# Token-major expert queries, spread over the step, in a two-layer hybrid decoder on one core

## The diff under test

- The query products change sides: the tokens are the stationary operand and 512 columns of the weights stream. A product of 8 such instructions gives two heads, token-major; ScalarE copies it out, TensorE turns it in four 128x128 pieces, and ScalarE copies those to `qT`. There are 4 such products per step in place of 8.
- The query weights come in 8 loads of 4 row chunks x 512 columns, where they came in 8 loads of 2 row chunks x 1024 columns. The first load of each product is given back to the ring after its fourth instruction, the second at the product's end. Before, four loads were held until the last head that used them was done.
- In ticks of the step: heads 0 and 1 take ticks 201 to 208, and the other three products one instruction every two ticks, up to tick 262. Before, heads 0 to 3 took ticks 193 to 208 and heads 4 to 7 ticks 242 to 257, at four instructions a tick.
- The gate products go from 3 instructions in 4 ticks to 2 in 3, which moves the output product from ticks 177 to 184 to ticks 185 to 192.
- Key scores and the top-16 search of a head come 8 ticks later, as does its softmax (9 ticks). The second step's mixer loses its head start of 10 ticks. The copy of the last block's normed tokens into PSUM comes 8 ticks later.
- The two small loads of the norm gains go from the SyncE queue to ScalarE's, and ScalarE runs one Sqrt ahead of the final norm.

```diff
@@ -64,7 +64,8 @@
 AUX_STEP = ("J0", "J1", "forget", "J2", "Z", "J3", "J5", "J4", "cmp_raw", "cmp_hidden", "cmp_kv",
-            "cmp_scores", "cmp_pT", "cmp_out", "foxT", "dilT", "nsaT", "mT0", "mT1", "h2T0", "h2T1")
+            "cmp_scores", "cmp_pT", "cmp_out", "foxT", "dilT", "nsaT", "mT0", "mT1", "h2T0", "h2T1",
+            "q0", "q1", "q2", "q3")
@@ -81,7 +82,7 @@
 J_SMALL, J_GATE, J_OUT, J_Q = 0, 6, 22, 24
-JOBS = 32
+JOBS = 28
 BY_ACT = [j < J_GATE or j >= J_Q or (j < J_OUT and (j - J_GATE) % 4 < 2) for j in range(JOBS)]
@@ -102,8 +103,8 @@
 TICKS = 256
-KEYS_AT = 16
-HP_FROM = TOPK * PH * (STEPS - 1) + 4
+KEYS_AT = 24
+HP_FROM = TOPK * PH * (STEPS - 1) + 8
@@ -140,7 +141,7 @@
     for i in range(4):
-        gate.append(spread(16, t, 3, 4))
+        gate.append(spread(16, t, 2, 3))
         if i == 0:
@@ -152,8 +153,9 @@
     out["x"] = out["out"][-1] + 1
-    q = spread(64, out["x"] + 8, 4, 1) + spread(64, 242, 4, 1)
-    out["q"] = [q[16 * h:16 * h + 16] for h in range(PH)]
+    t = out["x"] + 8
+    out["q"] = [spread(8, t, 1, 1)] + [spread(8, u, 1, 2) for u in (t + 10, t + 28, t + 46)]
+    out["turn"] = [q[7] + 2 for q in out["q"]]
     return out
@@ -164,16 +166,16 @@
 T_NORM2 = TK["x"] + 2
-FIRST = TK["q"][0][15] + 1 - TICKS
-SECOND = TK["q"][1][15] + 1 - TICKS
-EARLY = 10
-assert TK["out"][-1] < T_NORM2 and T_NORM2 + 5 < TK["q"][0][0] and TK["q"][0][15] < TICKS - 64 + KEYS_AT
-assert TK["q"][3][15] < 242 and TK["q"][7][15] < TICKS + TK["gain1"] - EARLY
+FIRST = TK["turn"][0] + 2 - TICKS
+SECOND = FIRST + 3
+assert TK["turn"][3] + 1 < TICKS + TK["gain1"]
+assert TK["out"][-1] < T_NORM2 and T_NORM2 + 5 < TK["q"][0][0] and TK["turn"][0] + 1 < TICKS - 64 + KEYS_AT
+assert TK["turn"][1] + 1 < TICKS + KEYS_AT
 assert H0 + HP * (HEADS - 1) + 10 <= TK["mT"]
 def first_tick(s):
-    return TICKS * (s - 1) - (EARLY if s == 1 else 0)
+    return TICKS * (s - 1)
@@ -221,6 +223,7 @@
         merged = proj[:, C_DV:C_DV + D]
+        nq = merged.rearrange("p (a c) -> p a c", a=2)
         value = sb("value", [P, NB, 768])
@@ -403,11 +406,14 @@
             USED_BEFORE[n] = n_used
-            n_used += c is not None and c % 4 < 3
+            n_used += (n - L_Q) % 2 == 0 if n >= L_Q else c is not None and c % 4 < 3
         USES = n_used
             return wring[:, n % WSLOTS, :]
+
+        def quad_of(s, n):
+            return slot(LOADS * s + n)[:, 0:2048].rearrange("p (k c) -> p k c", k=4)
@@ -435,8 +441,10 @@
                 eng.wait_ge(aux_full, AUX[s]["cmp_raw"] + 1)
+            elif (n - L_Q) % 2 == 0:
+                eng.wait_ge(w_used, USES * s + USED_BEFORE[n] + 1)
             else:
-                eng.wait_ge(pmm_full, JOBS * s + J_Q + 4 * ((n - L_Q) // 4) + 4)
+                eng.wait_ge(pmm_full, JOBS * s + J_Q + (n - L_Q) // 2 + 1)
@@ -497,8 +505,6 @@
                 sp.dma_start(ident[:, :], c_ident).then_inc(s_ident, 16)
-                sp.dma_start(rawg[:, :], gains[0].rearrange("(k c) -> k c", c=P)).then_inc(n_landed, 16)
-                sp.dma_start(rawg2[:, :], norm2_g[0].rearrange("(k c) -> k c", c=P)).then_inc(n_landed, 16)
                 for s in range(STEPS):
@@ -530,8 +536,10 @@
                     sp.dma_start(gain, norm2_g[l].partition_broadcast(P)).then_inc(g_landed, 16)
-                    for c in range(2):
-                        chunk(s, L_Q + 4 * c, peer_w_q, c * D)
+                    for q in range(8):
+                        load(s, L_Q + q, quad_of(s, L_Q + q),
+                             peer_w_q[l].rearrange("(k p) c -> p k c", p=P)[:, 4 * (q % 2):4 * (q % 2) + 4,
+                                                                           512 * (q // 2):512 * (q // 2) + 512])
                 sp.wait_ge(h_done, 2 * STEPS)
@@ -769,6 +777,10 @@
+                    def turned_queries(q):
+                        pe.wait_ge(pmm_act, act_jobs(JOBS * s + J_Q + q))
+                        turn(f"q{q}", [nq[:, q % 2, c * P:(c + 1) * P] for c in range(4)])
+
                     yield TK["gain1"]
@@ -817,27 +829,27 @@
                     turn("h2T1", [x[:, b, k * P:(k + 1) * P] for k in range(4, 8)])
-                    for hd in range(PH):
-                        for a in range(PK):
-                            for k in range(KC):
-                                n = 8 * a + k
-                                yield TK["q"][hd][n]
-                                j = J_Q + hd
-                                if n == 0:
-                                    if hd == 0:
-                                        pe.wait_ge(aux_done, aux["h2T1"] + 1)
-                                    pmm_free(pe, s, j)
-                                w = pair_of(s, L_Q + 4 * (hd // 4) + k // 2)
-                                if hd % 4 == 0 and a == 0 and k % 2 == 0:
-                                    landed(pe, s, L_Q + hd + k // 2)
-                                c = (hd % 4) * 256 + a * P
-                                last = mmul(pmm[:, j % 2, a * P:(a + 1) * P], w[:, k % 2, c:c + P], hT[:, k, :],
-                                            start=(k == 0), stop=(k == KC - 1))
+                    for q in range(4):
+                        j = J_Q + q
+                        for k in range(KC):
+                            yield TK["q"][q][k]
+                            if k == 0:
+                                if q == 0:
+                                    pe.wait_ge(aux_done, aux["h2T1"] + 1)
+                                pmm_free(pe, s, j)
+                            if k % 4 == 0:
+                                landed(pe, s, L_Q + 2 * q + k // 4)
+                            last = mmul(pmm[:, j % 2, :], hT[:, k, :], quad_of(s, L_Q + 2 * q + k // 4)[:, k % 4, :],
+                                        start=(k == 0), stop=(k == KC - 1))
+                            if k == 3:
+                                last.then_inc(w_used, 1)
                         last.then_inc(pmm_full, 1)
+                        yield TK["turn"][q]
+                        turned_queries(q)
                     s, u = g // PH, g % PH
-                    pe.wait_ge(pmm_act, act_jobs(JOBS * s + J_Q + u))
+                    pe.wait_ge(aux_done, AUX[s][f"q{u // 2}"] + 1)
                     if g >= 1:
@@ -876,6 +888,8 @@
                 steps = [0]
+                act.dma_start(rawg[:, :], gains[0].rearrange("(k c) -> k c", c=P)).then_inc(n_landed, 16)
+                act.dma_start(rawg2[:, :], norm2_g[0].rearrange("(k c) -> k c", c=P)).then_inc(n_landed, 16)
@@ -1104,11 +1118,17 @@
                     deviation(s, b, 0)
-                    for hd in range(PH):
-                        yield TK["q"][hd][15]
-                        j = J_Q + hd
-                        act.wait_ge(pmm_full, JOBS * s + j + 1)
-                        A(qT[:, hd, :, :], pmm[:, j % 2, 0:256].rearrange("p (a t) -> p a t", a=PK), ACT.Copy).then_inc(pmm_act, 1)
+                    for t, q, half in sorted([(TK["q"][q][7], q, 0) for q in range(4)]
+                                             + [(TK["turn"][q] + 1, q, 1) for q in range(4)]):
+                        yield t
+                        if half == 0:
+                            j = J_Q + q
+                            act.wait_ge(pmm_full, JOBS * s + j + 1)
+                            A(nq[:, q % 2, :], pmm[:, j % 2, :], ACT.Copy).then_inc(pmm_act, 1)
+                        else:
+                            full(f"q{q}")
+                            A(qT[:, 2 * q:2 * q + 2, :, :].rearrange("p h a t -> p (h a t)"), paux[:, :],
+                              ACT.Copy).then_inc(aux_done, 1)
@@ -1145,11 +1165,13 @@
                         diagonal(n)
-                    if -1 <= g < UNITS - 1 and j == 5:
+                    if -1 <= g < UNITS - 1 and j == 14:
                         softmax_exp(g + 1)
+                    if tick == TICKS * STEPS + 2:
+                        chain(A(stat[:, 3:4], eps[:, :], ACT.Sqrt))
                     for lane in lanes:
                         lane.to(tick)
-                    if tick == TICKS * (STEPS - 1) + 3:
+                    if tick == TICKS * (STEPS - 1) + 11:
                         act.wait_ge(h_done, 2 * STEPS)
```

## What the kernel has to compute

```python
def peer_ffn(x, w_q, sub_keys, u, v):
    ...
    def block(xb):                                   # 128 tokens
        q = (xb @ w_q).reshape(PEER_BLOCK, PEER_HEADS, 2, PEER_D_KEY // 2)
        s = jnp.einsum('thpd,pnd->thpn', q, sub_keys).astype(jnp.float32)
        v_half, i_half = lax.top_k(s, k)
        cand = v_half[:, :, 0, :, None] + v_half[:, :, 1, None, :]
        ...
        top_s, pos = lax.top_k(cand.reshape(PEER_BLOCK, PEER_HEADS, k * k), k)
        expert = jnp.take_along_axis(cand_idx..., pos, axis=-1)
        g = jax.nn.softmax(top_s, axis=-1)
        act = jax.nn.gelu(jnp.einsum('td,thkd->thk', xb, u[expert]))
        return jnp.einsum('thk,thkd->td', (g * act), v[expert])

def reference(...):
    for l in range(DEPTH):
        h = rms_norm(x, norm1_g[l])
        proj = h @ w_in[l]
        ...                                          # four branches from proj
        gates = jax.nn.sigmoid(mg).reshape(B, S, N_BRANCHES, D)
        merged = (gates[:, :, 0] * (o_fox @ w_br_fox[l]) + ...)
        x = x + merged @ w_out[l]
        h2 = rms_norm(x, norm2_g[l])
        x = x + peer_ffn(h2, peer_w_q[l], peer_sub_keys[l], peer_u[l], peer_v[l])
    return rms_norm(x, final_g)
```

## Baseline

| what | before |
| --- | --- |
| median of 3 runs | 1939.01 us |
| profiled execution, its own time | 1941.52 us |
| span in the profile | 1939.7 us |
| TensorE busy, share | 1605.5 us, 83% |
| VectorE busy, share | 1356.5 us, 70% |
| GpSimd busy, share | 1147.4 us, 59% |
| ScalarE busy, share | 395.0 us, 20% |
| moved by DMA | 740.24 MB, mean 382 GB/s |
| query products, L834, 128x128 x1024 | 129.7 us busy |
| dense products, L570, 128x512 x1024 | 498.3 us busy |

### Profiler output for the unedited kernel

The page is one execution under the profiler, slowest core; times in us unless marked ns, Lnnn a source line. Parts: engine busy times, 40 slices in busy tenths (PEclk is TensorE's granted clock), DMA queues, the critical chain, the costliest instruction groups (busy, mean ns, idle before and its releaser), DMA issues.

```text
span 1939.7 us, 19736 instructions
## 1 busy us (share of the span) xinstructions
PE 1605.5 (83%) x5128; PEld 773.1 (40%) x5128; DVE 1356.5 (70%) x3708; ACT 395.0 (20%) x1214; POOL 1147.4 (59%) x1085
## 2 busy tenths in 40 slices
PE   8998599999786777899888578999988677777776
PEld 3544534454352533444335243444434352222222
DVE  1431477879777776787866767796887687777754
ACT  2421211322120121131212011132212112111111
POOL 2000277556567776565666777664666677777774
PEclk9999899999997889999998889999998898999998
DMA  9656699999999999999999999999999999999997
GB/s 364 239 198 229 270 414 411 408 412 411 407 399 382 391 411 403 403 409 411 411 405 381 407 373 411 410 405 402 393 411 411 396 349 407 400 409 409 409 409 285
DMA packets 211879, 740.24 MB, mean 382 GB/s; under 512 B 21816, under 2 KB 34724, under 8 KB 211768
## 3 DMA queue, kind: packets, MB, share of 16 engines
q0 software_dynamic: 147984, 537.42, 70.2%
q1 hardware_dynamic: 63784, 201.56, 27.0%
HBM read 737.86 MB, written 1.05 MB: 381 GB/s over the span
## 4 chain that ended last, share of the span: by engine, by line
PE 36%; DMA 31%; DVE 13%; issue 11%; POOL 7%; ACT 2%; POOLq 0%; SPq 0%; DVEq 0%; ACTq 0%
DMA rows<-in_peer_v_dram,gidx 27%; PE acc L856 14%; PE pmm L570 11%; POOL rows L1177 7%; PE pmm L834 5%; DVE rows L1568 4%; DMA rows<-in_peer_u_dram,gidx 2%; DVE x L1594 1%; DMA wring<-in_w_in_dram 1%; PE pmm L606 1%; PE psc L630 1%; DMA wring<-in_peer_w_q_dram 1%; PE ppo L654 1%; PE ppo L645 1%; PE paux L558 1%
## 5 line engine op out<-in xcount | busy, mean ns | idle before, releaser
L856 PE MATMUL acc<-rows,diag 128*128 128x512 f32 x1552 | 811.5, 651 | 265.6 <-DMA rows<-in_peer_v_dram,gidx 243.4
L1177 POOL DMA_INDIRECT rows<-in_peer_u_dram,gidx x512 | 549.2, 1073 | 392.7 <-issue 122.2
L1177 POOL DMA_INDIRECT rows<-in_peer_v_dram,gidx x512 | 572.4, 1118 | 191.9 <-issue 134.0
L856 PEld LDWEIGHTS acc<-rows,diag 128*128 128x128 f32 x1552 | 288.4, 202 | 692.6 <-DMA rows<-in_peer_v_dram,gidx 411.2
L1568 DVE CUSTOM_DVE_ANT_0 rows<-rows,hn 128x1024 f32<-128x1024 f32 x388 | 473.5, 1222 | 114.5 <-DMA rows<-in_peer_u_dram,gidx 107.1
L570 PE MATMUL pmm<-wring,hT 128*128 128x512 f32 x1024 | 498.3, 606 | 10.8 <-DMA wring<-in_w_in_dram 6.8
L570 PEld LDWEIGHTS pmm<-wring,hT 128*128 128x128 f32 x1024 | 188.4, 195 | 206.5 <-issue 186.3
L1568 DVE CUSTOM_DVE_ANT_0 rows<-rows,pmm 128x1024 f32<-128x1024 f32 x124 | 151.2, 1220 | 66.5 <-DMA rows<-in_peer_u_dram,gidx 64.6
L1130 ACT ACTIVATE diag<-ident,wv 128x128 f32<-128x128 f32 x388 | 144.4, 393 | 171.3 <-DVE wv L1587 152.2
L1594 DVE SCALAR_TENSOR_TENSOR x<-rows,wv,x 128x1024 f32<-128x1024 f32 x124 | 159.2, 1284 | 20.8 <-DMA rows<-in_peer_v_dram,gidx 20.5
L834 PEld LDWEIGHTS pmm<-hT,wring 128*128 128x128 f32 x1024 | 128.8, 202 | 37.1 <-issue 20.5
(11 more groups left out here) (253 smaller groups left out, 1204.6 us busy)
## 6 DMA issues: line engine op xcount, KB each, us to landing
wring<-in_w_in_dram SPq DMA_DIRECT2D x96, 1024.0 KB, 9.6
wring<-in_peer_w_q_dram SPq DMA_DIRECT2D x32, 1024.0 KB, 9.9
wring<-in_w_in_dram SPq DMA_DIRECT2D x16, 1040.0 KB, 9.7
wring<-in_w_out_dram SPq DMA_DIRECT2D x16, 1024.0 KB, 9.2
wring<-in_nsa_w_v_dram SPq DMA_DIRECT2D x8, 1024.0 KB, 31.1
rows<-in_peer_u_dram,gidx POOLq DMA_INDIRECT x512, 11.3
rows<-in_peer_v_dram,gidx POOLq DMA_INDIRECT x512, 11.6
w1k<-in_nsa_w_k_dram SPq DMA_DIRECT2D x2, 2048.0 KB, 22.6
```

Of the source, the lines that this page charges most:

```text
L856: last = mmul(acc[:, half, :], diag[:, m % NDIAG, :], rows[:, n % ROWS, 512 * half:512 * half + 512], start=first, stop=True, skip_group_c ...
L1177: nc.gpsimd.indirect_dma_start(out=rows[:, n % ROWS, :], out_offset=None, in_=table.rearrange("l e d -> (l e) d"), in_offset=bass.Indirect ...
```

## Forecast, written ahead of the run

DMA engines, full at about 409 GB/s after the first mixer, bound the kernel. Hand-over −16, dips −6, table load −1 and slower gates +4 sum to −19 us: 1920 us, range 1903 to 1935 us.

## On the chip

The kernel needs nearly the same time, 0.43% less.

The changed kernel takes 1931.02 us (median of 6 runs, 1929.57 to 1936.89) against 1939.44 us before in the same session: a ratio of 0.9957, 95% interval 0.9944 to 0.997. That is 8.4 us faster where 19 were forecast. The profiled executions differ by 9.8 us (spans 1939.7 and 1929.9 us).

The account below looks back on a forecast made before the run.

Parts of the forecast that it names:

- the hand-over: Passage into the expert stage near 200 us, where DMA engines are not full; claimed net gain of 16 us.
- the dips: Stretches below 409 GB/s where query products come in bursts; two shown lack 4.3 + 7.4 us, 6 us expected back.
- What bounds the kernel: After the first mixer DMA engines are full at about 409 GB/s, so only stretches where they are not count.
- The standing at the hand-over goes: Near 200 us, engines waiting as the expert stage begins: about 20 us of standing was to go.
- the wait for loads: TensorE waits 16.30 us for weights of heads 4 to 7, because four ring slots come free together.
- the norm's early place: Second mixer's norm runs ahead of most first dot products through its 10-tick head start; VectorE stands 20.91 us, GpSimd 20.22 us.
- slower gates cost 4 us: Slower gate products lengthen the first mixer, where attention has less beside it: +4 us, an estimate.
- a longer query chain: Before the expert stage, heads 0 and 1 take 16 longer instructions, plus turn and second copy: estimated 4 us later.
- Bursts gone: Query products no longer come in bursts within the steps, so transfers dip less there: 6 us back.
- TensorE's work for queries hardly moves: Query products per step: 256 instructions were 32 us, 64 longer ones are 31 us, plus 16 turns.
- The table load leaves the final norm: At the kernel's end, a table load of 1.28 us leaves the final norm, counted as −1 us.
- GpSimd short of expert numbers at every head: Longer query chain and key scores eight ticks later cost 1 us at each of 32 heads: about 1950 us; slower 0.05.

## Afterwards

### Why the forecast of 1920 us had the direction and the hand-over, and missed the dips and the size

The main cause of the 8.4 us is the hand-over from the first mixer into the expert stage. Before, TensorE had to wait for query weights whose four ring slots came free together: the chain holds a transfer of 16.3 us, in which the engine stood 14.4 us and did eight instructions. What came behind it in program order waited too: the second mixer's norm on ScalarE, VectorE's dot products 20.9 us for that norm, GpSimd's gathers 20.2 us for the dot products. With the weights in pieces that go back to the ring one by one, that wait is gone and the first weighted sum of TensorE comes at 235.5 us instead of 245.9. What counts is the time that the transfers lost, their span less their bytes at 411 GB/s. From the start of the query products to VectorE's second gelu argument of the expert stage, behind the standing, they lost 26.5 us before and 13.2 us after, 13.3 us less. The first mixer lost 6.5 us more, so 6.8 us remain, of 9.8 us between the two profiles.

Point by point:

- **What bounds the kernel: right.** Behind the hand-over slices of the span move up to 414 GB/s, and in the 1,680 us and more from the first gelu argument to the last the transfers lost only some 34 us in either kernel, so only stretches where they are not full count.
- **The standing at the hand-over goes: right, and its two causes can be told apart.** The forecast named the wait for loads and the norm's early place. In the kernel before, with only the norm's head start taken away, GpSimd still stood 13.7 us, since ScalarE's copies of the later query products, which waited for the same loads, stood ahead of the expert stage's first tanh; the time was 1935.5 us, 3.8 us less. With the new query products, the gates and key scores at their old ticks and the head start kept, GpSimd stood 2.7 us, and the time was 1928.6 us, against 1928.9 us without the head start. The new products and loads are the root; the norm's place matters only while TensorE waits. That it is the return of the slots piece by piece, and not the smaller number of instructions, is read from the trace (between 184 and 200 us 1 GB/s moved before and 210 after) and was not run apart.
- **That the hand-over is worth 16 us, and slower gates cost 4 us: failed by size, and what came near did so by luck.** The 16 us were about 20 us of standing less 4 us for a longer query chain. The standing was priced by how long engines stood, but transfers went on meanwhile (330 GB/s from 220 to 245 us): the stretch from the first expert numbers to the second gelu argument lost 8.8 us before and 1.2 us after, a gain of 7.6 us. The query chain took 1.9 us more from its start to the first expert numbers, but its stretch lost 12.0 us where it lost 17.7, as weights now move in it: 5.7 us of gain where 4 us of cost stood. The two errors cancel in part, so that 13.3 us stand where 16 were forecast. The first mixer lost 6.5 us more, not 4. Of the 6.6 us by which it ended later, some 5 are TensorE's clock, which before the query products stood at the lower of its two levels (1.2 GHz) for 10.2 us after and for 0.7 us before. With half of that time taken off, the query products start at 185.0 us on average in the three profiles with the slower gates and at 183.5 us in the five with the faster ones, so that the gates themselves cost some 1.5 us, an estimate. In all, 6.8 us came where 12 were forecast.
- **Bursts gone, 6 us back from the dips: failed, and this is the step of the mechanism that fell.** The dips did close, by 15.2 us in the last 96 ticks of the steps, more than forecast. But 13.6 us were lost in other ticks: 8.3 in ticks 103 to 167, 4.5 in the first 32 ticks of a step, 0.8 elsewhere. What stays is 1.6 us, no more than profiles differ. With the last three query products put back into a burst, all else as changed, the kernel took 1931.5 us, as with the spreading; the loss in the last 96 ticks rose by 4.3 us and in the first 32 ticks fell by 5.0. Nor was it the gates' pace (put back: 1933.2 us) or the key scores' delay: with both back, ticks 103 to 167 lost 5.2 us instead of 12.2, the last 96 ticks 13.7 instead of 7.9. Slower gates alone, in the kernel before, took 5.6 us of loss out of the last 96 ticks and put 5.2 into ticks 103 to 167, and the time was 5.5 us longer. In the profiles of the two kernels and the six variants the losses behind the hand-over add up to 32.5 to 35.8 us, wherever they fall.
- **Where the losses sit.** In the three steps with a mixer beside them, the stretches in which no dense weights were moving lost 22.9 us in 572 us before and 18.4 us in 510 us after; stretches with dense weights (packets of 1 KB and more on their queue) lost 7.5 us in 783 us and 8.4 us in 851 us. Gathers alone lose some 4% there, gathers beside dense loads about 1%. This fits losses that move with the loads: weights fetched earlier are missing later. Why the sum is so nearly the same was not isolated, and stays open.
- **TensorE's work for queries hardly moves: right.** 129.7 us before; 126.3 us after, and the turns beside it.
- **The table load leaves the final norm, 1 us: right.** ScalarE's timeline at the end, before and then after:

```profile
1932.40 1.06 ACT L886 ACTIVATE hn<-x 128x1024 f32<-128x1024 f32 x1 [7.79 <-DVE x L1600]
1933.37 0.19 ACT L886 ACTIVATION_READ_ACCUMULATOR hn<-x 128x1 f32 x1
1933.57 1.28 ACT L887 ACT_TABLE_LOAD   x1
1934.87 0.29 ACT L887 ACTIVATE stat<-stat,eps 128x1 f32<-128x1 f32 x1
```

```profile
1912.94 1.28 ACT L1171 ACT_TABLE_LOAD   x1
...
1923.89 1.06 ACT L900 ACTIVATE hn<-x 128x1024 f32<-128x1024 f32 x1 [7.73 <-DVE x L1622]
1924.86 0.19 ACT L900 ACTIVATION_READ_ACCUMULATOR hn<-x 128x1 f32 x1
1925.08 0.29 ACT L901 ACTIVATE stat<-stat,eps 128x1 f32<-128x1 f32 x1
```

  The load now runs while the last rows are still under way; from the start of ScalarE's part of the final norm to the end of the span 7.3 us became 6.0. The Trainium skill's page "ScalarE: Activation LUTs", section "What ACT_TABLE_LOAD costs", gives 1283 ns for such a load, and the trace's 1.28 us agrees.
- **The way in which it would have become slower, GpSimd short of expert numbers at every head, did not come.** With gates and key scores back at their old ticks the kernel took 1928.9 us, ratio 0.9945 (0.9928 to 0.9962); the whole change has 0.9957 (0.9944 to 0.997). If the delay costs anything in all, it is not clear of the runs' spread.

### What to carry to other kernels

Where transfers bound a kernel, price a wait by the bytes that were not moved during it, not by how long an engine stood. A dip closed at one place is a gain only if no other opens: add the losses up over whole steps before counting one. And where a ring of buffers serves in-order engines, give buffers back one by one; here four that came free together made one wait, and everything written behind it in program order inherited it.

### What the runs showed of the hardware that was not expected

- **Pieces of 2 KB moved a little slower than pieces of 4 KB.** On the queue of the dense loads a packet of 4 KB took 169 ns on average in both kernels; the 16,384 packets of 2 KB that the new query loads bring took 88 ns, so two of them 177 ns, 4.5% more for the same bytes. Spread over 16 engines, 16,384 x 3.8 ns is some 4 us of transfer time, an estimate from these durations. The Trainium skill's page "DMA: Bandwidth & Descriptors", section "Why small descriptors are slow (HBM only)", states a fixed overhead of about 3 cycles per packet beside one cycle per 32 bytes; by that, two packets of 2 KB would cost 134 cycles for 131, an estimate of 2%. The direction agrees, the measured difference is about twice that. What it costs this kernel in all was not run alone.
- **TensorE's clock fell behind short waits in one profile, and behind the same waits in another it did not.** After, between 165 and 170 us, where the engine waits three times (1.56, 0.69 and 0.69 us) for the turned product, and in the 5 us behind; the first line is an earlier fall, in the attention branches:

```profile
80.00:85.00 5.00, 5.00 (x16) 2.64 (x17) 0.74 (x3) 1.27 (x4) 0.00 (x0) 0.74 0.21 83
...
165.00:170.00 5.00, 2.26 (x9) 1.61 (x10) 1.27 (x2) 1.19 (x2) 0.00 (x0) 0.78 0.88 349
170.00:175.00 5.00, 5.00 (x7) 1.88 (x6) 0.00 (x0) 0.00 (x0) 0.00 (x0) 0.54 0.00 0
```

  (Columns: stretch, length, busy time of TensorE, its weight loads, VectorE, ScalarE and GpSimd, granted clock, DMA share, GB/s.) Between 165 and 170 us the engine was busy for 2.26 of 5 us, and then it ran at a granted clock of 0.54 of its 2.4 GHz, close to the lower level of 1.2 GHz. The output product's 32 instructions, which begin there, took 16.5 us. In the kernel before the same three waits (1.57, 0.69 and 0.69 us, up to 165.4 us) come ahead of the same product, the clock stayed up, and it took 14.0 us:

```profile
165.00:170.00 5.00, 4.60 (x11) 2.20 (x12) 0.00 (x0) 0.35 (x1) 0.00 (x0) 1.00 0.14 58
```

  Two variants of the changed kernel that run the same instructions in the first mixer (gates at their old pace in both, key scores at their old ticks in one) were at the lower level for 6.8 and 0.5 us of it, and their query products started at 187.5 and 184.1 us. So the first mixer's length differs by some 3 us without any change to it. What decides whether the clock falls was not isolated.
